# All projection weights are cast to bf16 in DRAM first, on GpSimd's queue, and loaded from there

## The chip, the cores and the metric

The kernel runs on the 8 cores of one Trainium2 chip, each core on one sequence of the batch with the same program and no exchange between cores. The time is in device microseconds, of the slowest core; the median of several executions is compared.

## The reference

A decoder layer with two groups of heads, for `x` of 8 × 4096 × 1024 in f32. All of the work is set by two matrices: `w_in` (1024 × 6144) and `w_out` (2048 × 1024).

```python
xn = rms_norm(h, ln_g)
proj = jnp.einsum('bsd,de->bse', xn, w_in)
b_gate, c_gate, x_conv, g_conv, x_lru, g_lru = jnp.split(proj, splits, axis=-1)
y_conv = short_conv_mixer(b_gate, c_gate, x_conv, conv_w)          # causal, width 3
y_conv = headwise_rms_norm(y_conv, N_CONV_HEADS, conv_out_g) * jax.nn.silu(g_conv)
y_lru = rg_lru_mixer(x_lru, lru_conv_w, lru_conv_b, w_a, b_a, w_i, b_i, lam)  # width 4, gates, scan
y_lru = headwise_rms_norm(y_lru, N_LRU_HEADS, lru_out_g) * jax.nn.silu(g_lru)
h = h + jnp.einsum('bse,ed->bsd', jnp.concatenate([y_conv, y_lru], -1), w_out)
return rms_norm(h, final_g)
```

## The kernel before

A core takes its sequence in 8 stages `n` of 512 positions (`TC`). In a stage eight groups `j` follow one another. A group has 128 columns of each of the six parts of the projection, so six projections of 8 matmuls (L430) with 1.57 MB of bf16 weights. `conv_chunk` takes four of the parts through the short convolution, `lru_chunk` two through the recurrence: two gate matmuls (L524, L529), a scan (L551), a norm (L559). The results go to `yT`, and `out_tile` multiplies them by `w_out` (L586) in 4 tiles of 128 positions, one stage later. `in_tile` loads a tile of `x`, squares it on ACT (L388), scales it (L395) and transposes it on PE (L403) into `xnT`; the four tiles of stage `n + 1` are worked on during stage `n`.

Weights lie in three buffers `wbuf` (`NWS`), one group each. In DRAM they are f32. `load_group` casts a group on the way into its buffer with a DMA of POOL's queue (only that queue casts) in the first one to three stages (`SPLIT`: groups 0 and 1 once, 2 to 4 twice, 5 to 7 three times), 17 such loads in all. With the last of them it writes the bf16 buffer back to the DRAM scratch `wsc`, and later stages load that on SP's queue, 47 times. `w_out` (f32, 8.4 MB) is cast by POOL's queue in 8 loads into `wout`, which stays on the chip.

What sets the order: the kernel records all operations (`P.add`, and `dma` at L298), and `Prog.schedule` (L65) orders them by a list schedule with durations written by hand. A DMA occupies its issuing engine for 0.1 us (POOL 1.5) and then one common DMA line (`dma_free`) for `nbytes / 220e3` us. The result is one fixed order per engine, with semaphore waits in front; an instruction that waits holds up all behind it on its engine, on SP also all later transfers. The DMA of POOL's queue are in POOL's order with its arithmetic (L489, L537, L548, L568).

The main loop:

```python
for tt in range(4):
    in_tile(tt)
for n in range(NT):
    for j in range(8):
        wslot, parts = load_group(n, j)
        if n == WOUT_N and j < 4: load_wout(j)
        if n + 1 < NT and j < 4: in_tile((n + 1) * 4 + j)
        conv_chunk(n, j, wslot, parts)
        lru_chunk(n, j, wslot, parts)
        ...
```

Of the kernel before, what the change touches and what calls it, by code (L numbers as in the profile page):

```python
# [10 lines left out]
BF16 = mybir.dt.bfloat16  # L11
# [3 lines left out]
ENGS = ("pe", "act", "dve", "pool", "sp")  # L15
# [13 lines left out]
class Prog:  # L29
# [35 lines left out]
    def schedule(self, sync_lat=0.15):  # L65
        ops = self.ops
        n = len(ops)
        succ = [[] for _ in range(n)]
        npred = [0] * n
        for o in ops:  # L70
            npred[o.idx] = len(o.deps)
            for d in o.deps:
                succ[d].append(o.idx)
        eng_free = {e: 0.0 for e in ENGS}
        avail = {e: {} for e in ENGS}
        dma_free = 0.0
        for o in ops:
            o.fin = None
            if npred[o.idx] == 0:
                avail[o.eng][o.idx] = 0.0  # L80
        order = {e: [] for e in ENGS}
        done = 0
        cur_tbl = None
        self.nswitch = 0
        while done < n:
            best = None
            for e in ENGS:
                a = avail[e]
                if not a:
                    continue  # L90
                ef = eng_free[e]
                if e == "act":
                    c = min((max(rt, ef) + (TBL_PEN if (ops[i].tbl is not None and ops[i].tbl != cur_tbl) else 0.0), i)
                            for i, rt in a.items())
                else:
                    c = min((max(rt, ef), i) for i, rt in a.items())
                if best is None or c < best[0]:
                    best = (c, e)
            (st, idx), e = best
            del avail[e][idx]  # L100
# [91 lines left out]
D = 1024  # L192
# [8 lines left out]
SPLIT = (2, 5)  # L201
# [18 lines left out]
def build_program(NT=8, taps=False):  # L220
# [130 lines left out]

    wcount = [0]

    def load_group(n, j):
        slot = wcount[0] % NWS
        wcount[0] += 1
        parts = ["wb%d.%d" % (slot, s) for s in range(6)]
        ready_n = 1 if j < SPLIT[0] else (2 if j < SPLIT[1] else 3)
        cast_load = n < ready_n
        if cast_load:  # L360
            dma("pool", wbuf[slot][:].rearrange("p k e -> p (k e)").rearrange("p (a b) -> p a b", b=2048),
                win_d[j].rearrange("p (a b) -> p a b", b=2048), [], parts, "wb%d" % slot, 128 * 6144 * 4)
            if NT > n + 1 and n == ready_n - 1:
                dma("sp", wsc_d[j], wbuf[slot][:].rearrange("p k e -> p (k e)"), parts, ["wsc%d" % j],
                    "ws%d" % slot, 1572864)
        else:
            dma("sp", wbuf[slot][:].rearrange("p k e -> p (k e)"), wsc_d[j], ["wsc%d" % j], parts,
                "wl%d" % slot, 1572864)
        return slot, parts

    def load_wout(q):
        src = wout_d.rearrange("p (c d) -> p c d", d=D)
        for hh in range(2):
            dma("pool", wout[:, q * 4 + 2 * hh:q * 4 + 2 * hh + 2, :], src[:, q * 4 + 2 * hh:q * 4 + 2 * hh + 2, :], [],
                ["wout%d.%d" % (q, hh)], "wo%d%d" % (q, hh), 1048576)
    WOUTR = ["wout%d.%d" % (q, hh) for q in range(4) for hh in range(2)]
# [312 lines left out]
```

How the kernel before makes its waits and increments, by code:

```python
    def emit(self, handles, sems, get_dma_sem):  # L129
# [33 lines left out]
                        sem = get_dma_sem(p.dma_key)  # L163
                    else:
                        if p.eng == "pe" and e == "pe" and o.kind != "dma":
                            continue
                        key = ("e", p.eng)
                        sem = sems[p.eng]
                    if need.get(key, (None, 0))[1] < p.count:
                        need[key] = (sem, p.count)
                for key, (sem, val) in need.items():
                    if waited.get(key, 0) < val:
                        h.wait_ge(sem, val)
                        waited[key] = val
                        nwait += 1
                inst = o.emit(h)
# [1 line left out]
                    if o.kind == "dma":  # L178
                        inst.then_inc(get_dma_sem(o.dma_key), 16)
                    else:
                        inst.then_inc(sems[e], 1)
        h = handles["sp"]
        fin = {}
        for i in self.final_dma:
            o = ops[i]
            fin[o.dma_key] = max(fin.get(o.dma_key, 0), o.count)
        for k, v in fin.items():
            h.wait_ge(get_dma_sem(k), v)
        self.nwait = nwait
```

## Time and profile before

| | |
|---|---|
| time, median of 3 | 1225.14 us (1225.11 to 1270.79) |
| profiled execution | 1226.19 us; span of its slowest core 1225.2, of the eight cores 1215.1 to 1225.2 |
| PE, PEld busy | 82%, 36% of the span |
| ACT, DVE, POOL busy | 74%, 70%, 42% |
| DMA, POOL's queue (q0) and SP's (q1) | 31.20 MB and 138.12 MB, 15.3% and 31.4% of 16 engines' span |
| DRAM read, written | 171.14 MB, 29.36 MB |

PE and PEld are the matmul and the weight-load side of TensorE, DVE is VectorE, ACT ScalarE, POOL GpSimd, SP the engine that only issues DMAs (SPq is its queue). A busy PE is not a PE at its peak. An arrow `<-` after an idle time names what ended it. In rows on DMA, a record is one packet as the profiler noted it; the bytes of a record are those written. Rows of the trace are of the slowest core, core 1.

### The profile page before, as it was taken

What the parts mean: (1) busy time and instruction counts of PE and PEld (TensorE: products, weight loads), DVE (VectorE), ACT (ScalarE), POOL (GpSimd) and SP (SyncE); (2) the same over time, 40 slices, a digit from 0 to 9 for tenths busy, and PEclk for the clock granted to TensorE, in tenths of its full rate; (3) what the DMA queues carried; (4) which work ended last, traced back from release to release, by engine and by line L of the source; (5) the groups of instructions that cost most, each with busy time, mean ns of one, the idle gap of its engine ahead of it and who ended that gap; (6) DMA issues with size and microseconds to landing.
All of it is one profiled execution on the core that took longest, in us unless ns stands there. A gap on an engine that the chain in (4) does not pass through costs nothing.

```text
span 1225.2 us, 16558 instructions; the slowest of 8 cores (1215.1 to 1225.2 us)
## 1 busy us (share of the span) xinstructions
PE 1007.1 (82%) x4616; PEld 441.6 (36%) x4616; DVE 853.5 (70%) x1123; ACT 901.3 (74%) x1284; POOL 514.9 (42%) x681
## 2 busy tenths in 40 slices
PE   0671689888988998888998898888889889999927
PEld 0230233333433443333333433333334333344403
DVE  1463388886677677877687777877787777678723
ACT  1475478788787678878788788878888787788841
POOL 3233145554446345444444444434354434345420
PEclk9985799999999999999999999999999999999969
DMA  9995855975352963443243333443343233332002
GB/s 194 204 221 103 162 129 146 193 161 128 147 198 45 258 188 138 155 172 131 93 172 138 131 113 135 155 172 103 122 155 135 89 121 129 130 138 87 35 35 103
DMA packets 28438, 170.36 MB, mean 139 GB/s; under 512 B 5422, under 2 KB 5550, under 8 KB 19132
## 3 DMA queue, kind: packets, MB, share of 16 engines
q1 hardware_dynamic: 22636, 138.12, 31.4%
q0 software_dynamic: 5712, 31.20, 15.3%
q8 instruction: 38, 0.62, 0.2%
q14 instruction: 52, 0.43, 0.1%
HBM read 171.14 MB, written 29.36 MB: 164 GB/s over the span
## 4 chain that ended last, share of the span: by engine, by line
PE 27%; DVE 22%; issue 19%; ACT 19%; POOL 7%; DMA 3%; DVEq 1%; SPq 0%; ACTq 0%; POOLq 0%
PE ps L430 17%; PE ps L586 7%; DVE l L516 6%; DVE l L551 5%; POOL l L548 3%; DMA xin<-x 2%; DVE l L565 2%; ACT L535 1%; POOL yT L568 1%; DVE l L512 1%; DVE cB L474 1%; ACT l L535 1%; ACT l L502 1%; POOL l L537 1%; DMA wbuf<-w_in_r 1%
## 5 line engine op out<-in xcount | busy, mean ns | idle before, releaser
L430 PE MATMUL ps<-xnT,wbuf 128*128 128x512 bf16 x3072 | 713.3, 386 | 19.4 <-DMA wbuf<-w_in_r 10.5
L430 PEld LDWEIGHTS ps<-xnT,wbuf 128*128 128x128 bf16 x3072 | 302.8, 99 | 381.1 <-issue 48.9
L586 PE MATMUL ps<-wout,yT 128*128 128x512 bf16 x1024 | 231.7, 381 | 5.7 <-POOL yT L568 4.9
L516 DVE SCALAR_TENSOR_TENSOR l<-l,PAR 128x512 f32<-128x512 f32 x192 | 170.6, 889 | 17.8 <-DVE l L516 0.5
L586 PEld LDWEIGHTS ps<-wout,yT 128*128 128x128 bf16 x1024 | 100.4, 98 | 126.0 <-issue 9.8
L537 POOL TENSOR_TENSOR l<-l 128x512 f32<-128x512 f32 x64 | 70.5, 1102 | 159.1 <-ACT l L535 159.0
L548 POOL TENSOR_TENSOR l<-l 128x512 f32<-128x512 f32 x64 | 88.9, 1389 | 111.9 <-DVE l L545 76.4
L568 POOL TENSOR_TENSOR yT<-l 128x512 bf16<-128x512 f32 x64 | 87.0, 1360 | 87.1 <-DVE l L565 76.9
L551 DVE TENSOR_TENSOR_SCAN l<-l,HS 128x512 f32<-128x512 f32 x64 | 88.0, 1375 | 50.8 <-POOL l L548 50.8
L557 ACT ACTIVATE lH<-l 128x512 bf16<-128x512 f32 x64 | 40.3, 629 | 101.4 <-DVE l L551 96.0
L489 POOL TENSOR_TENSOR yT<-cB,cSG 128x512 bf16<-128x512 f32 x64 | 89.9, 1405 | 57.6 <-DVE cB L486 34.1
L565 DVE SCALAR_TENSOR_TENSOR l<-l,PAR 128x512 f32<-128x512 f32 x64 | 52.8, 825 | 38.2 <-ACT l L563 38.2
L477 ACT ACTIVATE cY<-cB 128x512 bf16<-128x512 f32 x64 | 40.0, 626 | 49.9 <-DVE cB L474 49.9
L559 PE MATMUL ps<-lH,blk 128*128 128x512 bf16 x64 | 25.6, 400 | 53.8 <-ACT lH L557 51.0
L512 DVE TENSOR_SCALAR l<-l,PAR 128x512 f32<-128x512 f32 x64 | 39.1, 611 | 41.8 <-ACT l L502 41.7
L465 DVE SCALAR_TENSOR_TENSOR cB<-cA,PAR,cB 128x512 f32<-128x512 f32 x64 | 63.8, 997 | 5.9 <-DVE cB L463 0.6
L453 DVE TENSOR_TENSOR cA<-ps,cB 128x512 f32<-128x512 f32 x64 | 43.7, 684 | 31.8 <-PE ps L430 24.9
L403 PE MATMUL ps<-idb,xn 128*128 128x128 bf16 x256 | 22.3, 238 | 53.0 <-DVE xn L395 44.6
L591 DVE TENSOR_TENSOR xr<-ps,xr 128x512 f32<-128x512 f32 x64 | 43.7, 683 | 26.7 <-PE ps L586 26.4
L524 PE MATMUL ps<-lUB,gw 128*128 128x512 bf16 x64 | 24.5, 383 | 42.2 <-DVE lUB L522 38.5
L445 ACT ACTIVATE cB<-ps 128x512 f32<-128x512 f32 x64 | 37.6, 587 | 29.2 <-PE ps L430 29.2
L602 DVE SCALAR_TENSOR_TENSOR xr<-xr,sto,fgb 128x1024 f32<-128x1024 f32 x32 | 41.9, 1310 | 24.4 <-POOL sto L600 24.4
(75 smaller groups left out, 1475.8 us busy)
## 6 DMA issues: line engine op xcount, KB each, us to landing
wbuf<-wsc SPq DMA_DIRECT2D x47, 1536.0 KB, 6.5
wbuf<-w_in_r POOLq DMA_DIRECT2D x17, 1536.0 KB, 15.5
xr<-x SPq DMA_DIRECT2D x33, 512.0 KB, 5.8
out<-xr SPq DMA_DIRECT2D x32, 512.0 KB, 2.7
xin<-x SPq DMA_DIRECT2D x31, 512.0 KB, 8.0
wsc<-wbuf SPq DMA_DIRECT2D x8, 1536.0 KB, 8.8
wout<-w_out_r POOLq DMA_DIRECT2D x8, 512.0 KB, 57.8
lng<-ln_g SPq DMA_DIRECT2D x1, 512.0 KB, 16.1
```

Source lines behind the costliest of these rows:

```text
L430: last = h.matmul(bank[b], lhsT=wbuf[wslot][:, k, col0:col0 + 128], rhs=xnT[ns][:, k, :], start=(k == 0), stop=(k == NK - 1))
L453: P.add("dve", lambda h: h.tensor_tensor(out=A[:, 2:TC + 2], in0=bank[b_c], in1=Bt[:], op=ALU.mult), reads=["ps%d" % b_c, rB], writes=[rA] ...
L465: P.add("dve", lambda h: h.scalar_tensor_tensor(out=Bt[:], in0=A[:, 1:TC + 1], scalar=pw(1), in1=Bt[:], op0=ALU.mult, op1=ALU.add), reads= ...
L489: P.add("pool", lambda h: h.tensor_tensor(out=yT[ys][:, j, :], in0=Bt[:], in1=SG[:], op=ALU.mult), reads=[rB, rSG], writes=["yT%d.%d" % (y ...
L512: P.add("dve", lambda h: h.tensor_scalar(out=T2[:], in0=T1[:, 3:TC + 3], scalar1=pw(6), scalar2=pw(7), op0=ALU.mult, op1=ALU.add), reads=[ ...
L516: P.add(eng, (lambda h, k=k: h.scalar_tensor_tensor(out=T2[:], in0=T1[:, 3 - k:TC + 3 - k], scalar=pw(6 - k), in1=T2[:], op0=ALU.mult, op1 ...
L537: P.add("pool", lambda h: h.tensor_tensor(out=T1[:, 0:TC], in0=T3[:], in1=T3[:], op=ALU.mult), reads=[r3], writes=[r1, r1h], dur=T_POOL_TT)
L548: P.add("pool", lambda h: h.tensor_tensor(out=T4[:], in0=T4[:], in1=T1[:, 0:TC], op=ALU.mult), reads=[r4, r1, r1h], writes=[r4], dur=T_POO ...
L551: P.add("dve", lambda h: h.tensor_tensor_scan(out=T2[:], data0=T3[:], data1=T4[:], initial=HS[:, j:j + 1], op0=ALU.mult, op1=ALU.add), rea ...
L565: P.add("dve", lambda h: h.scalar_tensor_tensor(out=T2[:], in0=T2[:], scalar=pw(12), in1=T4[:], op0=ALU.mult, op1=ALU.mult), reads=[r2, r4 ...
L568: P.add("pool", lambda h: h.tensor_tensor(out=yT[ys][:, 8 + j, :], in0=T2[:], in1=T5[:], op=ALU.mult), reads=[r2, r5], writes=["yT%d.%d" % ...
L586: last = h.matmul(bank[b], lhsT=yT[ys][:, c, tt * 128:(tt + 1) * 128], rhs=wout[:, c, half * 512:(half + 1) * 512], start=(c == 0), stop=( ...
```

## The change

A new function `precast_weights` runs once, after the first four `in_tile`. It issues 12 DMAs on POOL's queue that go from DRAM to DRAM and cast on the way: the eight groups of `w_in` into `wsc`, then `w_out` in four quarters into a new scratch `wosc`. `load_group` loads every group from `wsc` on SP's queue, in every stage, and nothing is written back any more; `load_wout` loads the four quarters from `wosc` on SP's queue. The scheduler gets one DMA line for each issuing engine in place of the common one.

```diff
-        dma_free = 0.0
+        dma_free = {e: 0.0 for e in ENGS}
...
-                t0 = max(st + o.dur, dma_free)
-                dma_free = t0 + o.lat
+                t0 = max(st + o.dur, dma_free[e])
+                dma_free[e] = t0 + o.lat
...
+    wosc_d = dr("wosc", [128, 16 * D], BF16, kind="Internal")
...
+    def precast_weights():
+        for j in range(8):
+            dma("pool", wsc_d[j].rearrange("p (a b) -> p a b", b=2048), win_d[j].rearrange("p (a b) -> p a b", b=2048),
+                [], ["wsc%d" % j], "pc%d" % j, 128 * 6144 * 6)
+        for q in range(4):
+            dma("pool", wosc_d[:, q * 4096:(q + 1) * 4096].rearrange("p (a b) -> p a b", b=2048),
+                wout_d[:, q * 4096:(q + 1) * 4096].rearrange("p (a b) -> p a b", b=2048),
+                [], ["wosc%d" % q], "pco%d" % q, 128 * 4096 * 6)
+
     def load_group(n, j):
         slot = wcount[0] % NWS
         wcount[0] += 1
         parts = ["wb%d.%d" % (slot, s) for s in range(6)]
-        ready_n = 1 if j < SPLIT[0] else (2 if j < SPLIT[1] else 3)
-        cast_load = n < ready_n
-        if cast_load:
-            dma("pool", wbuf[slot][:].rearrange("p k e -> p (k e)").rearrange("p (a b) -> p a b", b=2048),
-                win_d[j].rearrange("p (a b) -> p a b", b=2048), [], parts, "wb%d" % slot, 128 * 6144 * 4)
-            if NT > n + 1 and n == ready_n - 1:
-                dma("sp", wsc_d[j], wbuf[slot][:].rearrange("p k e -> p (k e)"), parts, ["wsc%d" % j],
-                    "ws%d" % slot, 1572864)
-        else:
-            dma("sp", wbuf[slot][:].rearrange("p k e -> p (k e)"), wsc_d[j], ["wsc%d" % j], parts,
-                "wl%d" % slot, 1572864)
+        dma("sp", wbuf[slot][:].rearrange("p k e -> p (k e)"), wsc_d[j], ["wsc%d" % j], parts,
+            "wl%d" % slot, 1572864)
         return slot, parts
...
+        dma("sp", wout[:, q * 4:(q + 1) * 4, :].rearrange("p c d -> p (c d)"), wosc_d[:, q * 4096:(q + 1) * 4096],
+            ["wosc%d" % q], ["wout%d" % q], "wo%d" % q, 1048576)
+    WOUTR = ["wout%d" % q for q in range(4)]
...
     for tt in range(4):
         in_tile(tt)
+    precast_weights()
```

The order moves on every engine. In the built program a cast of `w_in` stands as one DMA of 48 rows of 16384 elements, since both of its sides are contiguous in DRAM (`wsc<-w_in_r 48x16384`); on POOL the twelve casts stand among the first tiles' small operations, ahead of all arithmetic of the groups. Line numbers of the changed kernel are one off (L299 is L300, L430 is L429).

First SP, from the first prefetches of tiles of `x` on; `xin` and `xr` are buffers of such tiles, `d_...` the semaphores of DMAs, `s_...` those of engines. Before:

```order
L299 DMA xin0<-x 128x1024 [waits d_xin0,s_act,s_dve]
L299 DMA xin1<-x 128x1024 [waits d_xin1,s_act,s_dve]
L299 DMA xin2<-x 128x1024 [waits s_act,s_dve,d_xin2]
L299 DMA xr1<-x 128x1024 [waits s_dve,d_xrl1,s_act]
L299 DMA wsc<-wbuf0 128x6144 [waits d_wb0]
L299 DMA wsc<-wbuf1 128x6144 [waits d_wb1]
L299 DMA xin0<-x 128x1024 [waits s_act,s_dve,d_xin0]
```

and now:

```order
L300 DMA xin0<-x 128x1024 [waits d_xin0,s_act,s_dve]
L300 DMA xin1<-x 128x1024 [waits d_xin1,s_act,s_dve]
L300 DMA xin2<-x 128x1024 [waits s_act,s_dve,d_xin2]
L300 DMA xr1<-x 128x1024 [waits s_dve,d_xrl1,s_act]
L300 DMA wbuf0<-wsc 128x6144 [waits d_pc0]
L300 DMA xin0<-x 128x1024 [waits d_xin0,s_act,s_dve]
L300 DMA xin1<-x 128x1024 [waits d_xin1,s_act,s_dve]
L300 DMA xin2<-x 128x1024 [waits d_xin2,s_act,s_dve]
L300 DMA wbuf1<-wsc 128x6144 [waits d_pc1]
L300 DMA xin0<-x 128x1024 [waits d_xin0,s_act,s_dve]
L300 DMA wbuf2<-wsc 128x6144 [waits d_pc2]
```

The load of weight buffer 0 now has the place of a write-back, behind tiles 4 to 6 and a residual tile, and the load of buffer 1 stands behind tiles 7 to 9.

Then PE in stage 0, at a group and the beginning of the next (`L479` or `L478` is the norm of the convolution branch, `L524` and `L529`, or `L523` and `L528`, are the gates). Before, from group 3:

```order
L430 MATMUL ps<-xnT0,wbuf0 128x512 [waits d_wb0]
L430 MATMUL ps<-xnT0,wbuf0 128x512 x31
L430 MATMUL ps<-xnT0,wbuf0 128x512 [waits s_act]
L430 MATMUL ps<-xnT0,wbuf0 128x512 x7
L479 MATMUL ps<-cY21,ones 128x512 [waits s_act]
L430 MATMUL ps<-xnT0,wbuf0 128x512 [waits s_dve]
L430 MATMUL ps<-xnT0,wbuf0 128x512 x7
L430 MATMUL ps<-xnT0,wbuf1 128x512 [waits d_wb1]
L430 MATMUL ps<-xnT0,wbuf1 128x512 x7
L524 MATMUL ps<-lUB0,gw 128x512 [waits s_dve,s_act]
L430 MATMUL ps<-xnT0,wbuf1 128x512 x8
L529 MATMUL ps<-lUB0,gw 128x512 [waits s_act]
```

and now, from group 0 (groups 1 to 6 keep both gates in this place):

```order
L429 MATMUL ps<-xnT0,wbuf0 128x512 [waits d_wl0]
L429 MATMUL ps<-xnT0,wbuf0 128x512 x31
L429 MATMUL ps<-xnT0,wbuf0 128x512 [waits s_act]
L429 MATMUL ps<-xnT0,wbuf0 128x512 x7
L429 MATMUL ps<-xnT0,wbuf0 128x512 [waits s_dve]
L429 MATMUL ps<-xnT0,wbuf0 128x512 x7
L478 MATMUL ps<-cY20,ones 128x512 [waits s_act]
L523 MATMUL ps<-lUB0,gw 128x512 [waits s_dve,d_gw00,d_gw01,d_gw10,d_gw11,s_act]
L528 MATMUL ps<-lUB0,gw 128x512 [waits s_act]
L429 MATMUL ps<-xnT0,wbuf1 128x512 [waits d_wl1]
```

Both gates of a group now stand ahead of the next group's first projection, where before they lay among two or three of its projections.

Last ACT, at the first evacuations of group 0 (`L445` or `L444` copies the first projection, `L460` or `L459` is the SiLU of the third; `L388` or `L387` squares a tile of `x`). Before:

```order
L445 ACTIVATE cB0<-ps 128x512 [waits s_pe]
L460 ACTIVATE cSG0<-ps 128x512 [waits s_pe]
L477 ACTIVATE cY20<-cB0 128x512 [waits s_dve]
L502 ACTIVATE l1_0<-ps 128x512 [waits s_pe]
L481 ACTIVATE cA0<-ps,epsb 128x512 [waits s_pool,s_pe]
```

and now:

```order
L444 ACTIVATE cB0<-ps 128x512 [waits s_pe]
L387 ACTIVATE junk,sti1<-xin0 128x1024 [waits s_act,d_xin0,s_dve]
L387 ACTIVATE junk,sti0<-xin1 128x1024 [waits s_act,s_dve,d_xin1]
L459 ACTIVATE cSG0<-ps 128x512 [waits s_pe]
L387 ACTIVATE junk,sti1<-xin2 128x1024 [waits d_xin2,s_act,s_dve]
L476 ACTIVATE cY20<-cB0 128x512 [waits s_dve]
```

The squares of tiles 7, 8 and 9 now stand between the evacuations of group 0, and each waits for its tile.

## Rows read from the trace of the kernel before

**Rows 1.** Busy tenths in 40 slices of 30.6 us: PE, and the DMA engines.

```profile
PE   0671689888988998888998898888889889999927
...
DMA  9995855975352963443243333443343233332002
```

**Rows 2.** Timeline of ACT: start us, us; first evacuations of groups 0, 1, 3, 7, 8, 24, 32.

```profile
43.95 0.60 ACT L445 ACTIVATE cB<-ps 128x512 f32<-128x512 f32 x1 [11.31 <-PE ps L430]
63.62 0.58 ACT L445 ACTIVATE cB<-ps 128x512 f32<-128x512 f32 x1
135.63 0.60 ACT L445 ACTIVATE cB<-ps 128x512 f32<-128x512 f32 x1 [17.05 <-PE ps L430]
188.98 0.60 ACT L445 ACTIVATE cB<-ps 128x512 f32<-128x512 f32 x1
203.64 0.59 ACT L445 ACTIVATE cB<-ps 128x512 f32<-128x512 f32 x1
484.42 0.58 ACT L445 ACTIVATE cB<-ps 128x512 f32<-128x512 f32 x1
623.61 0.58 ACT L445 ACTIVATE cB<-ps 128x512 f32<-128x512 f32 x1
```

**Rows 3.** Timeline of PE: group 0, group 3, and 40 matmuls of stage 1.

```profile
40.28 11.30 PE L430 MATMUL ps<-xnT,wbuf 128*128 128x512 bf16 x40 [1.05 <-DVE xnT L407]
...
131.96 11.54 PE L430 MATMUL ps<-xnT,wbuf 128*128 128x512 bf16 x40 [10.47 <-DMA wbuf<-w_in_r]
...
306.03 8.79 PE L430 MATMUL ps<-xnT,wbuf 128*128 128x512 bf16 x40
```

**Rows 4.** Timeline of POOL: the fourth casting load, and the next two.

```profile
87.23 0.62 POOL L299 DMA_DIRECT2D wbuf<-w_in_r  x1 [1.32 <-PE ps L403]
...
117.10 1.15 POOL L299 DMA_DIRECT2D wbuf<-w_in_r  x2
```

**Rows 5.** DMA queues, 5 to 10 and 10 to 15 us: records, MB, share.

```profile
q0 software_dynamic: 48, 0.59, 81.1%
q1 hardware_dynamic: 41, 0.17, 16.0%
...
q0 software_dynamic: 55, 0.68, 76.6%
q1 hardware_dynamic: 52, 0.21, 26.4%
```

**Rows 6.** DMA queues, 40 to 60 us.

```profile
q0 software_dynamic: 429, 2.56, 75.5%
q1 hardware_dynamic: 419, 1.56, 24.5%
```

**Rows 7.** Timeline of SP: prefetched tiles, a residual tile, the write-backs.

```profile
28.22 7.88 SPq L299 DMA_DIRECT2D xin<-x  x3
37.65 0.33 SPq L299 DMA_DIRECT2D xr<-x  x1
38.08 13.52 SPq L299 DMA_DIRECT2D wsc<-wbuf  x2
```

**Rows 8.** DMA issues, 20 to 40 us: KB each, us from issue to landing.

```profile
wsc<-wbuf SPq DMA_DIRECT2D x1, 1536.0 KB, 42.8
```

**Rows 9.** DMA queue, 198 to 212 us: one casting load alone.

```profile
q0 software_dynamic: 144, 1.57, 58.7%
```

**Rows 10.** DMA queues, 20 to 25 us: `gw` beside tiles of `x`.

```profile
q1 hardware_dynamic: 414, 1.51, 91.9%
q0 software_dynamic: 413, 0.05, 15.6%
```

**Rows 11.** Timelines of ACT and PE: group 0 from SiLU's table to its last gate.

```profile
48.22 1.28 ACT L460 ACT_TABLE_LOAD   x1 [3.67 <-PE ps L430]
...
58.37 0.38 PE L529 MATMUL ps<-lUB,gw 128*128 128x512 bf16 x1 [0.93 <-ACT l L526]
```

More of the change, by code:

```diff
@@ L357, in load_group @@
         parts = ["wb%d.%d" % (slot, s) for s in range(6)]
-        ready_n = 1 if j < SPLIT[0] else (2 if j < SPLIT[1] else 3)
-        cast_load = n < ready_n
-        if cast_load:
-            dma("pool", wbuf[slot][:].rearrange("p k e -> p (k e)").rearrange("p (a b) -> p a b", b=2048),
-                win_d[j].rearrange("p (a b) -> p a b", b=2048), [], parts, "wb%d" % slot, 128 * 6144 * 4)
-            if NT > n + 1 and n == ready_n - 1:
-                dma("sp", wsc_d[j], wbuf[slot][:].rearrange("p k e -> p (k e)"), parts, ["wsc%d" % j],
-                    "ws%d" % slot, 1572864)
-        else:
-            dma("sp", wbuf[slot][:].rearrange("p k e -> p (k e)"), wsc_d[j], ["wsc%d" % j], parts,
-                "wl%d" % slot, 1572864)
+        dma("sp", wbuf[slot][:].rearrange("p k e -> p (k e)"), wsc_d[j], ["wsc%d" % j], parts,
+            "wl%d" % slot, 1572864)
         return slot, parts
     def load_wout(q):
[L372 to L376, printed above, removed]
+        dma("sp", wout[:, q * 4:(q + 1) * 4, :].rearrange("p c d -> p (c d)"), wosc_d[:, q * 4096:(q + 1) * 4096],
+            ["wosc%d" % q], ["wout%d" % q], "wo%d" % q, 1048576)
+    WOUTR = ["wout%d" % q for q in range(4)]
     def in_tile(g):
```

## The prediction, as it was recorded before the changed kernel ran

> **What bounds the kernel now.** I read the slices of the span first [rows 1]: from the sixth slice on PE is busy eight or nine tenths and the DMA engines in most slices two to five, so DMA does not set the pace there. The first four slices are the other way round: the DMA engines stand at 9 9 9 5 while PE has 0 6 7 1. The evacuations of the first projection of each group (L445) date the stages [rows 2]: group 0 at 43.95 us, stage 1 at 203.64, stage 3 at 484.42, stage 4 at 623.61. A stage that is under way takes 623.61 − 484.42 = 139.2 us; stages 1 and 2 together take 280.8, that is 2.4 more than two of those; stage 0 takes 159.7 although it has no output tiles. So what can be won or lost lies in stage 0 and ahead of it, and everything behind follows at 139.2 us a stage. In stage 0 the timeline of PE shows groups 0 to 2 from 40.28 us and group 3 at 131.96 [rows 3]. POOL issues the casting load of buffer 2 (group 5) at 87.23 and those of group 3 and 4 only at 117.10 [rows 4], behind its own arithmetic. That hole of about 40 us is what the change takes away: casts that stand in POOL's order.
>
> **What it adds and moves.** All 17 casting weight loads and 8 casting loads of `wout` go, and so do the 8 write-backs. In their place are 12 casts from DRAM to DRAM, issued by POOL before any real work, and every weight load (64, not 47) and four loads of `wout` are on SP. In bytes that is less for POOL's queue than before (16.8 MB of bf16 against 30.9), but all of it now comes at once, and it is written to DRAM. Group 0 needs its cast, then a load from DRAM that stands in SP's order behind tiles 4 to 6 of `x` and one residual tile. Before, that slot was a write-back for which nobody was waiting.
>
> **How two queues share the engines.** From 5 to 15 us both queues have work. In the two windows POOL's queue (q0) gets 48 and 55 records, SP's (q1) 41 and 52 [rows 5]; from 40 to 60 us it is 429 and 419 [rows 6]. Record for record, then, although one of q0 in the first window is 0.59 MB / 48 = 12.3 KB and one of q1 4 KB. A record of q0 is a whole row of the cast there: 24 KB read, 12 KB written. In the changed kernel the cast of a group has 48 rows of 16384 elements, three per engine, each 64 KB read and 32 KB written. If a turn stays a row, SP's queue gets one record of 4 or 12 KB per 64 KB row. That is the term on which all rests. Before, it already showed in small: the write-back issued at 38.08 landed 42.8 us later [rows 7, 8].
>
> **Price of a turn.** A 24 KB row took 16 × 10 × 0.789 / 103 = 1.22 us in [rows 5]; alone it took 16 × 14 × 0.587 / 128 = 1.03 us (128 rows among the 144 records) [rows 9]. By bytes read a 64 KB row is 64/24 of that: 2.75 to 3.25 us. The trace has no copy from DRAM to DRAM. If the written bytes count in DRAM like the read ones (96 KB for 64), the upper end is 3.25 × 1.5 = 4.9 us. Nothing excludes either end; I take the middle, 3.8 us: the rows at the start of the span, where these casts now run, are the dearer ones. A row of `w_out` (16 KB read) is a quarter, 0.95 us. The Trainium skill (HBM Reference, Specifications) gives a core about 358 GB/s when both cores of a pair stream. By it a turn of 16 rows, 1.57 MB of traffic, costs 4.4 us and the sum below is some 19 us longer; against it stands that the lone cast read 3.15 MB in 8.2 us, 384 GB/s [rows 9]. For SP's records I take 0.3 us for 4 KB beside a cast (0.19 beside the small records of `gw` [rows 10]) and 0.56 for 12 KB (three times 0.245 × 20 × 16 / 419 = 0.19 [rows 6]).
>
> **The sum, up to group 1.** Per engine:
> - Cast 0 from 5 us: 3 turns of 3.8 + 0.3 = 12.3, to 17.3 us. Of the 48 records of `lng`, `fgb` and tiles 0 to 3, 45 are left; they go one for one beside the small records of `gw`, 26 of each in 5 us [rows 10]: 8.7 us, to 26. The rest of `gw` ends at about 29. So tiles 0 to 3 come about when they came before.
> - From 29 us: casts 1 to 7, 21 rows. SP's tiles 4 to 6, a residual tile and then weight buffer 0 are issued from 28.22 to 38 us [rows 7]: 32 records of 4 KB and 8 of 12 KB. 21 turns of 4.1 = 86 us, to 115.
> - Then the casts of `w_out`, 32 rows: 11 turns of 0.95 + 0.3 and 8 of 0.95 + 0.56 = 25.8 us. Weight buffer 0 lands at 141 us and group 0 starts, against 40.28.
> - 13 turns are left for tiles 7 and 8, 16 us, to 157. The rest of tile 8, tile 9 and weight buffer 1 go alone: 3 + 8 records at 0.3 and 8 at 0.56, 8 us, to 165.
> - ACT now has the squares of tiles 7 and 8 between the first two evacuations of group 0. Tile 8 is there at 158. From the table load of the second evacuation to the end of the last gate matmul took 48.22 to 58.75 = 10.5 us [rows 11], so group 1 starts at 158 + 1 + 10.5 = 170 us and its first evacuation, 3.7 us behind the start as at 131.96 [rows 2, 3], is at 173.5.
>
> **The sum, to the end.** PE's new order has the two gate matmuls of a group ahead of the next group's projections all through stage 0. Before, only group 0 stood like that: 63.62 − 43.95 = 19.7 us from first evacuation to first evacuation [rows 2], of which 11.30 − 8.79 = 2.5 us are the slow first 40 matmuls [rows 3]. I take 17.2 us a group; groups 3 to 7 of before, in their mixed order, took (188.98 − 135.63) / 4 = 13.3, the lower bound. Seven of 17.2 are 120, so stage 1 begins at 294, 90 us later than 203.64. Stages 1 and 2 lose the 2.4 us. POOL issues 13 DMAs fewer (0.6 us each in [rows 4]); its idle time covers them and they count nothing, and uncovered they are worth 8 us. 1226.2 us (the profiled execution's own time, 1 us above its span and above the median of the three) + 90 − 2 − 1 to come to the median = **1313 us**.
>
> Its own range: at 2.75 us a row, 3 + 21 rows lose 1.05 each and 32 a quarter of that, −33; at 4.9, +35; at 13.3 us a group, 7 × 3.9 = −27. That is 1253 to 1348.
>
> **Rivals.**
> - *Turns finer than a row.* If the engines change queues inside a row, SP gets half of their time: half of 1.56 MB / (0.245 × 20 us) = 318 GB/s [rows 6], 159. The 3.1 MB of two `x` tiles, the residual tile and buffer 0 outstanding at 38 us take 20, group 0 starts at 58, evacuates at 62, and the next 3.1 MB take as long as a group. Eight groups of 17.2 lead to 199: −4 − 2, **1219 us**, no change; even with rows at 4.9 us the last cast is in by 29 + 7 × (14.7 + 4.5 + 2.4) = 180 us, and group 7 is due at 62 + 7 × 17.2 = 182. Against it stand the equal counts of [rows 5, 6] at 12.3 KB a record. The Trainium skill (DMA: Bandwidth & Descriptors, SWDGE vs HWDGE vs iDMA) calls a packet, the boundary at which an engine changes queues, preferably at most 4096 B, by which this rival would hold; the trace speaks against that for rows of 12.3 KB, and no row shows one of 32 KB.
> - *Faster.* The hole before group 3 closes, SP is not held (group 0 evacuates at 62 as above), and the new order runs stage 0 at 13.3 us a group: 62 + 8 × 13.3 = 168, −35 − 2: **1188 us**. It decides below (203.6 − 24.5 + 2 − 62) / 8 = 14.9 us a group. For it: the hole is real, and POOL's arithmetic no longer stands before a load. Against it: the gates that stand ahead of each next group, and all the counts above.
> - *Casts at the lone price, turns of rows*: the forecast's lower end, still over 2% slower.
>
> **Chances.** Turns of rows (slower) 0.64; finer turns 0.24 (same 0.23, slower 0.01); faster 0.12 (faster 0.11, same 0.01). About 2% is what a measurement of this kernel can tell from no change. That makes faster 0.11, same 0.24, slower 0.65. The range: below 1212 lie the faster rival and a little of the finer turns, above 1348 the forecast with both prices at their worst, 0.19 in all. The likeliest case's own range is 1253 to 1348.
>
> **What would show it.** In the changed profile: q0 and q1 with equal counts of records up to the end of the casts; group 0's first matmul at 110 to 175 us, waiting for buffer 0; tile 4's load landing late; group-to-group evacuations in stage 0 near 17 us from group 1 on; stages 3 to 6 at 139 us. First matmul near 55 us, with q1 moving far more records than q0, would make it wrong at the turn; a first matmul near 140 with a time near 1250 would make it wrong at the pitch. Casts that end well before 120 us would show that the price by bytes read is too high.

## The result and the profile after

The changed kernel takes 1376.93 us (median of 8, 1373.86 to 1377.82) beside 1227.04 us for the kernel before on the same chip (median of 7): a ratio of 1.1218, 95% interval 1.1205 to 1.1232. Slower was the right direction, but the time lies 29 us above the upper end of the range and 64 us above the value. (One execution of the kernel before and one each in experiments 2, 7, 9 and 10 was disturbed, with a lower clock and a longer time on some cores; these are left out.)

First the slices, PE and the DMA engines, 40 of 34.3 us, core 0 as in all rows of this kernel:

```profile
PE   0000045766889988889888988888898989889937
...
DMA  9999963124453244334433433333433323333002
```

In [rows 1] the DMA engines stand at 9 for three slices of 30.6 us; now it is five of 34.3, and PE has next to nothing in them. The page's groups name the waits (busy time, mean ns, then the idle time ahead of the group and what ended most of it):

```profile
L429 PE MATMUL ps<-xnT,wbuf 128*128 128x512 bf16 x3007 | 713.7, 389 | 74.1 <-DMA wbuf<-wsc 56.3
...
L387 ACT ACTIVATE junk<-xin 128x1024 bf16<-128x1024 f32 x31 | 32.6, 1053 | 149.6 <-DMA xin<-x 148.4
```

TensorE waited 56.3 us for weights, ACT 148.4 us for tiles of `x`. The timeline of ACT dates the stages as [rows 2] does (start us, us): groups 0, 1 and 8 (stage 1), then stages 3 and 4.

```profile
182.66 0.60 ACT L444 ACTIVATE cB<-ps 128x512 f32<-128x512 f32 x1 [28.83 <-PE ps L429]
215.23 0.58 ACT L444 ACTIVATE cB<-ps 128x512 f32<-128x512 f32 x1
356.51 0.60 ACT L444 ACTIVATE cB<-ps 128x512 f32<-128x512 f32 x1
633.25 0.58 ACT L444 ACTIVATE cB<-ps 128x512 f32<-128x512 f32 x1
772.02 0.58 ACT L444 ACTIVATE cB<-ps 128x512 f32<-128x512 f32 x1
```

Stage 1 begins at 356.5 us against 203.6, 153 us later, and that is all of the loss: stages 1 and 2 take 276.7 us (280.8 before), a later one 138.8 (139.2). Of the 153 us, 151.6 are there at group 1 (215.2 against 63.6).

On PE, tile 4, group 0 and group 1 (start, us; the bracket is the idle time ahead and what ended it):

```profile
121.92 1.01 PE L402 MATMUL ps<-idb,xn 128*128 128x128 bf16 x8 [79.88 <-DVE xn L394]
179.23 0.58 PE L429 MATMUL ps<-xnT,wbuf 128*128 128x512 bf16 x1 [56.30 <-DMA wbuf<-wsc]
...
209.91 4.89 PE L429 MATMUL ps<-xnT,wbuf 128*128 128x512 bf16 x15 [0.22 <-issue]
```

and the two queues (records, MB, share of 16 engines) from 60 to 80 us:

```profile
q0 software_dynamic: 94, 2.10, 93.1%
q1 hardware_dynamic: 95, 0.33, 7.1%
```

One for one, as in [rows 5, 6], though a row's record of q0 now has 32 KB (64 of its 94 records are rows, the rest have 4 bytes). From 100 to 120 us it is 81 and 82, from 140 to 160 us 201 and 201. The 2.10 MB are 64 rows, so a row takes 20 × 16 × 0.931 / 64 = 4.66 us. The load of weight buffer 0 on SP's queue was issued at 45.01 us and landed 134.1 us later; its counterpart in [rows 7, 8] took 42.8.

```profile
45.01 1.36 SPq L300 DMA_DIRECT2D wbuf<-wsc  x1
...
wbuf<-wsc SPq DMA_DIRECT2D x1, 1536.0 KB, 134.1
```

### The profile page after: what moved, and what is told of

Read it like the earlier page. It is cut to its first block, busy times and chain, and to the rows that moved or that the text cites. A ratio compares the mean times of both kernels' runs of the same rounds, so it can differ in the third digit from the quotient of the medians.

```text
span 1372.8 us, 16477 instructions; the slowest of 8 cores (1369.3 to 1372.8 us)
## 1 busy us (share of the span) xinstructions
PE 1007.3 (73%) x4524; PEld 442.6 (32%) x4616; DVE 852.8 (62%) x1123; ACT 917.0 (67%) x1294; POOL 502.6 (37%) x668
## 4 chain that ended last, share of the span: by engine, by line
PE 22%; DVE 19%; ACT 19%; issue 17%; another core or an unknown queue 11%; POOL 7%; DMA 2%; DVEq 1%; SPq 0%; ACTq 0%; POOLq 0%
PE ps L429 14%; PE ps L585 6%; DVE l L515 6%; DVE l L550 4%; POOL l L547 3%; DMA xr<-x 2%; DVE l L511 2%; ACT L534 1%; POOL l L536 1%; ACT lH L556 1%; ACT l L525 1%; ACT l L534 1%; DVE l L564 1%; DVE cB L473 1%
## 5 line engine op out<-in xcount | busy, mean ns | idle before, releaser
L429 PE MATMUL ps<-xnT,wbuf 128*128 128x512 bf16 x3007 | 713.7, 389 | 74.1 <-DMA wbuf<-wsc 56.3
L429 PEld LDWEIGHTS ps<-xnT,wbuf 128*128 128x128 bf16 x3072 | 303.9, 100 | 434.1 <-issue 105.3
L387 ACT ACTIVATE junk<-xin 128x1024 bf16<-128x1024 f32 x31 | 32.6, 1053 | 149.6 <-DMA xin<-x 148.4
L389 DVE TENSOR_SCALAR sti<-sti 128x1 f32<-128x1 f32 x32 | 4.7, 148 | 168.3 <-ACT junk L387 168.3
L392 POOL TENSOR_TENSOR sti<-sti,mhalf 128x1 f32<-128x1 f32 x32 | 25.1, 784 | 198.9 <-DVE sti L389 197.0
L558 PE MATMUL ps<-lH,blk 128*128 128x512 bf16 x63 | 24.3, 386 | 58.1 <-ACT lH L556 57.8
L464 DVE SCALAR_TENSOR_TENSOR cB<-cA,PAR,cB 128x512 f32<-128x512 f32 x64 | 60.1, 940 | 6.7 <-DVE cB L462 1.1
L444 ACT ACTIVATE cB<-ps 128x512 f32<-128x512 f32 x64 | 37.4, 585 | 34.8 <-PE ps L429 33.5
```

Of the source, the lines that this page charges most:

```text
L429: last = h.matmul(bank[b], lhsT=wbuf[wslot][:, k, col0:col0 + 128], rhs=xnT[ns][:, k, :], start=(k == 0), stop=(k == NK - 1))
L464: P.add("dve", lambda h: h.scalar_tensor_tensor(out=Bt[:], in0=A[:, 1:TC + 1], scalar=pw(1), in1=Bt[:], op0=ALU.mult, op1=ALU.add), reads= ...
```

## Experiments

Two theories went in. Theory A: the start of group 0 is set by turns of whole rows, each as dear as its read and written bytes together. Theory P: the pitch of stage 0 (20.2 us from group to group after group 1) is set by the new fixed order. Rivals: the rows have nothing to do with it, or bandwidth makes the pitch.

**1. Rows of 24 KB.**

```diff
-            dma("pool", wsc_d[j].rearrange("p (a b) -> p a b", b=2048), win_d[j].rearrange("p (a b) -> p a b", b=2048),
+            dma("pool", wsc_d[j].rearrange("(r q) e -> q r e", q=16), win_d[j].rearrange("(r q) e -> q r e", q=16),
```

> The changed kernel with the casts of w_in issued as rows of 6144 elements (24 KB read, 12 KB written) instead of 16384 (64 and 32 KB); bytes, order and everything else as they are. Theory A (a turn of the two queues is one whole row, whatever its size, and a row costs its read and written bytes): from 60 to 100 us of the changed kernel a 64 KB row took 20 x 16 x 0.933 / 64 = 4.66 us, so a 24 KB row takes 4.66 x 24 / 64 = 1.75 us. SP's 40 records ahead of group 0 (32 of 4 KB, 8 of 12 KB, 14 us in all) then cost 40 x 1.75 + 14 = 84 us from about 31 us on: first matmul of group 0 near 115 us instead of 179, stage 1 some 60 us earlier, total about 1315 us. If only the read bytes cost, a row takes 1.03 to 1.22 us as in the kernel before, and group 0 starts near 90 us, total about 1290. Theory B (the rows have nothing to do with it: buffer 0 is late because of its place behind the tiles of x, or because the casts take the bandwidth as such): group 0 starts within 15 us of 179 and the total is within 15 us of 1376.

1358.7 us (1.1064, 1.0982 to 1.1145). The queues from 80 to 100 us, then group 0 on PE and what follows it (core 3):

```profile
q0 software_dynamic: 181, 1.97, 83.5%
q1 hardware_dynamic: 179, 0.66, 16.9%
```

```profile
130.99 11.61 PE L429 MATMUL ps<-xnT,wbuf 128*128 128x512 bf16 x40 [47.15 <-DMA wbuf<-wsc]
148.97 3.57 PE L429 MATMUL ps<-xnT,wbuf 128*128 128x512 bf16 x8 [6.38 <-DVE cA L452]
174.47 0.58 PE L478 MATMUL ps<-cY,ones 128*128 128x512 bf16 x1 [21.93 <-ACT cY L476]
```

Again one for one. 1.97 MB are 160 rows, 20 × 16 × 0.835 / 160 = 1.67 us each, close to the 1.75 expected from all bytes and far from the 1.03 to 1.22 that a row of the same 24 KB took on its way into the chip. Group 0 comes 48 us earlier, not 64; stage 1 begins 22 us earlier (334.5 us) and the total gains only 18, because group 0 now stands 22 us behind ACT, which waits for tiles 7 to 9 in front of three squares (11.9, 15.1 and 6.6 us, L387 <-DMA xin): they still pay turns beside the casts.

**2. Rows of 8 KB.**

```diff
-            dma("pool", wsc_d[j].rearrange("p (a b) -> p a b", b=2048), win_d[j].rearrange("p (a b) -> p a b", b=2048),
+            dma("pool", wsc_d[j].rearrange("(r q) (a b) -> q a r b", q=16, b=2048),
+                win_d[j].rearrange("(r q) (a b) -> q a r b", q=16, b=2048),
```

> The changed kernel with the casts of w_in issued as rows of 2048 elements (8 KB read, 4 KB written); all else as it is. Theory A (turn = row, price by all bytes): a row takes 4.66 / 8 = 0.58 us, SP's 40 records cost 40 x 0.58 + 14 = 37 us from 31 us on: group 0 starts at 68 to 75 us, group 1 near 100, and with the pitch of 20.2 us of the changed kernel stage 1 begins near 245 us (now 356), total about 1265 us. The prediction's rival of finer turns put group 0 at 58 us and the total at 1219. Theory B (rows do not matter): group 0 within 15 us of 179, total within 15 us of 1376. The number of records per 20 us on the two queues should again be equal as long as both have work.

1311.2 us beside 1228.6. The queues from 60 to 80 us, and group 0 (core 5, lines one up):

```profile
q0 software_dynamic: 375, 1.47, 58.0%
q1 hardware_dynamic: 359, 2.23, 43.6%
```

```profile
86.29 12.52 PE L430 MATMUL ps<-xnT,wbuf 128*128 128x512 bf16 x48 [19.89 <-DMA wbuf<-wsc]
```

359 rows (1.47 MB) at 20 × 16 × 0.58 / 359 = 0.52 us. So 64, 24 and 8 KB rows cost 4.66, 1.67 and 0.52 us, near enough in proportion, and both queues still get equal counts. Theory A holds at all three sizes, with group 0 some 11 to 18 us later than its sum. But stage 1 begins at 287.7 us, not 245: groups 1 to 4 come 23 to 37 us apart, waiting mostly for tiles (from 90 to 288 us ACT waits 33.7 us for them and PE 5.7 for weights). Smaller rows do not end the casts of `w_in` earlier: the last row begins at 185 us, against 148 in the changed kernel.

**3. The plan, with group 0 left alone.**

```diff
-                [], ["wsc%d" % j], "pc%d" % j, 128 * 6144 * 6)
+                [], ["wsc%d" % j], "pc%d" % j, 128 * 6144 * (6 if j == 0 else 3))
...
-                [], ["wosc%d" % q], "pco%d" % q, 128 * 4096 * 6)
+                [], ["wosc%d" % q], "pco%d" % q, 128 * 4096 * 3)
```

> The changed kernel with other durations for the scheduler alone: the casts of groups 1 to 7 and of w_out stand in its plan with half the time. Same DMAs, same rows, same order on SP up to the load of weight buffer 1, other order of the groups on TensorE (gates among the next group's projections, as in the kernel before). Theory P (the pitch of 20.2 us a group in stage 0 comes from the fixed order, made for weights that come every 21 us): group 0 still starts near 179 and group 1 near 205 to 215 us, but the first evacuations then follow each 13 to 15 us, stage 1 begins near 313 us instead of 356, total about 1335 us. Theory W (the pitch comes from the weights or from bandwidth while the casts of w_out run): the pitch stays at 19 to 21 us and the total within 10 us of 1376.

1322.0 us (1.0765, 1.0718 to 1.0812). ACT's evacuations of group 1 and of stage 1 (core 3):

```profile
209.47 0.60 ACT L444 ACTIVATE cB<-ps 128x512 f32<-128x512 f32 x1 [2.47 <-PE ps L429]
...
303.01 0.60 ACT L444 ACTIVATE cB<-ps 128x512 f32<-128x512 f32 x1
```

(303.0 − 209.5) / 7 = 13.4 us a group, with the same DMAs (in the same order on SP up to the load of buffer 1): theory P. One group of each kernel, of the changed one first (us, busy us of PE, PEld, DVE, ACT, POOL, granted clock, DMA share, GB/s):

```profile
304.40:324.70 20.30, 13.44 (x52) 5.43 (x52) 9.80 (x14) 14.43 (x21) 6.04 (x9) 0.92 0.41 154
```

```profile
222.20:235.00 12.80, 11.83 (x61) 5.47 (x60) 11.02 (x13) 12.02 (x18) 7.58 (x10) 1.00 0.23 96
```

PE stands still 6.9 us of 20.3 there and 1.0 of 12.8 here; neither the DMA engines nor another engine is full in either. The granted clock, 2.4 GHz here throughout, was at a mean of 0.92 with the gaps. In the changed kernel that group's gaps are 1.06, 1.65, 2.13 and 1.97 us in front of the norms and gates (L558, L478, L523, L528), which stand directly behind the work that they need. From group 1 to stage 1 PE waits 47 us there in all, and none of it for weights.

**4. The scheduler's lines alone.** The kernel before with the first hunk of the diff and nothing else.

```diff
-        dma_free = 0.0
+        dma_free = {e: 0.0 for e in ENGS}
```

> The kernel before with only the scheduler's part of the change: one DMA line for each issuing engine in its plan. The weights are still cast on the way into their buffers. It separates the plan from the DMAs. Theory (the loss is in the DMAs of the first 180 us): within 25 us of the kernel before, 1200 to 1250 us. Rival (a good part of the loss is the new plan itself, whatever the DMAs do): 1260 us or more, with a pitch of 17 us and more per group in stage 0.

1251.0 us (1.0193, 1.0158 to 1.0227). In the kernel before, 22 us come from this edit alone, at the edge of what the theory allowed: the plan puts tile 4's transposes (the line of PE) ahead of group 0. How much of it the changed kernel pays was not tried. Evacuation of group 0 and of stages 1 and 3 (core 6), 63.8 us against 43.95, 219.1 against 203.6, 507.0 against 484.4:

```profile
52.10 1.01 PE L403 MATMUL ps<-idb,xn 128*128 128x128 bf16 x8 [14.30 <-DVE xnT L407]
...
63.75 0.58 ACT L445 ACTIVATE cB<-ps 128x512 f32<-128x512 f32 x1
219.08 0.58 ACT L445 ACTIVATE cB<-ps 128x512 f32<-128x512 f32 x1
507.00 0.58 ACT L445 ACTIVATE cB<-ps 128x512 f32<-128x512 f32 x1
```

**5. Both corrections.** The rows of experiment 2, and 3 in place of 6 in all casts' planned bytes (`128 * 6144 * 3`, `128 * 4096 * 3`).

```diff
-                [], ["wsc%d" % j], "pc%d" % j, 128 * 6144 * 6)
+                [], ["wsc%d" % j], "pc%d" % j, 128 * 6144 * 3)
```

> The changed kernel with both corrections: casts of w_in as rows of 2048 elements (8 KB read, 4 KB written), and half the time for all casts in the scheduler's plan, which puts the gates back among the next group's projections and the load of weight buffer 0 on SP behind one tile of x instead of three tiles and a residual tile. Theory (two independent terms, turns of whole rows and a fixed order made for late weights): group 0 waits for 16 turns of 0.52 us plus SP's own 7 us from about 34 us on and starts at 50 to 60 us. Then the casts set the pace: 192 rows of 0.52 us an engine, with about 45 us of SP's records between them, put the last cast of w_in at 165 to 175 us, stage 1 at 185 to 205 us (356 in the changed kernel), total 1205 to 1235 us, about the kernel before. If the terms do not add (another resource holds stage 0), stage 1 begins after 230 us and the total is above 1250 us.

1277.4 us (1.0416, 1.0358 to 1.0474). Group 0 starts at 66.4 us, but stage 1 at 260.0: the terms do not add. The first 220 us (columns as in experiment 3), one wait of ACT, and SP (core 1, line L388 one up):

```profile
0.00:220.00 220.00, 82.00 (x351) 36.44 (x352) 68.03 (x98) 66.83 (x100) 45.31 (x77) 0.83 0.98 169
```

```profile
189.64 1.06 ACT L388 ACTIVATE junk<-xin 128x1024 bf16<-128x1024 f32 x1 [33.46 <-DMA xin<-x]
```

```profile
91.28 68.78 SPq L300 DMA_DIRECT2D wbuf<-wsc  x4
```

The DMA engines are busy 98% of 220 us. A group costs 3.15 MB read and 1.57 written for the cast and 1.57 read again, twice the 3.15 of a straight cast. And SP, in its fixed order, waits from 91 to 160 us to issue four weight loads, each for its cast, while the tile that ACT wants stands behind them. The run does not separate the two: traffic or SP's order.

**6. A version from what was seen.** The kernel before, not the changed one, with the scheduler's lines of experiment 4 and these edits.

```diff
-SPLIT = (2, 5)
+SPLIT = (0, 4)
...
-                win_d[j].rearrange("p (a b) -> p a b", b=2048), [], parts, "wb%d" % slot, 128 * 6144 * 4)
+                win_d[j].rearrange("p (a b) -> p a b", b=2048), [], parts, "wb%d" % slot, 128 * 6144 * 2)
...
-            dma("pool", wout[:, q * 4 + 2 * hh:q * 4 + 2 * hh + 2, :], src[:, q * 4 + 2 * hh:q * 4 + 2 * hh + 2, :], [],
+            dma("pool", wout[:, q * 4 + 2 * hh:q * 4 + 2 * hh + 2, :], src[:, q * 4 + 2 * hh:q * 4 + 2 * hh + 2, :], ["yT0.11"],
```

> Not the change, but the kernel before, put together by what the runs showed: all eight groups of stage 0 are cast straight into their buffers and nothing is written back in stage 0 (groups 0 to 3 are written back in stage 1, 4 to 7 in stage 2), the casts of w_out are issued after most of stage 0, and the scheduler plans a casting load with half its time and one DMA line for each engine. Theory: a straight cast reads 3.15 MB in 8 to 10 us, less than the 13.3 us that a group takes in the mixed order, so nothing holds stage 0: group 0 evacuates near 45 us, stage 1 begins at 45 + 8 x 13.4 = 152 us instead of 204, total about 1175 us. Rival: POOL's arithmetic ahead of each casting load, or the added casts in stages 1 and 2, take it back: total 1200 us or more.

1217.0 us (0.9910, 0.9894 to 0.9926): a little faster than both kernels, but 42 us above the 1175 expected and above the rival's 1200. Evacuations of group 0 and of stages 1 and 2 (core 3):

```profile
57.89 0.58 ACT L445 ACTIVATE cB<-ps 128x512 f32<-128x512 f32 x1
170.63 0.58 ACT L445 ACTIVATE cB<-ps 128x512 f32<-128x512 f32 x1
334.39 0.57 ACT L445 ACTIVATE cB<-ps 128x512 f32<-128x512 f32 x1
```

Stage 0 takes 112.7 us (159.7 before), so straight casts keep up. Stage 1 takes 163.8 (130.3 before), so the rival holds; which of its two causes, POOL's arithmetic or the added casts, made it is not separated here.

**7. Place on SP.** The changed kernel with 3 for 6 in every cast, the cast of group 0 too; its effect beyond experiment 3 is that buffer 0 stands behind one tile.

```diff
-                [], ["wsc%d" % j], "pc%d" % j, 128 * 6144 * (6 if j == 0 else 3))
+                [], ["wsc%d" % j], "pc%d" % j, 128 * 6144 * 3)
```

> The changed kernel with half the time for all casts in the scheduler's plan (in the run before this one of the kind the cast of group 0 kept its time): rows of 64 KB as in the change, but the load of weight buffer 0 on SP now behind one tile of x instead of three and a residual tile. Theory (the place in SP's order counts one whole row a record): 16 turns of 5.0 us instead of 40 from about 31 us on, so group 0 starts near 112 us instead of 179; buffer 1 is still behind four more tiles, 5 turns beside rows of w_in and 35 beside rows of w_out of 1.2 us, so group 1 starts near 185 us; then 13.4 us a group, stage 1 near 283 us, total about 1302 us. Rival: the load of buffer 0 waits for something else than its turns (its cast, or bandwidth): group 0 within 15 us of 179.

1321.8 us (1302 expected). On PE (core 6):

```profile
123.31 0.59 PE L429 MATMUL ps<-xnT,wbuf 128*128 128x512 bf16 x1 [34.69 <-DMA wbuf<-wsc]
...
156.50 3.57 PE L429 MATMUL ps<-xnT,wbuf 128*128 128x512 bf16 x8 [21.95 <-DVE cA L452]
188.42 0.59 PE L478 MATMUL ps<-cY,ones 128*128 128x512 bf16 x1 [28.35 <-ACT cY L476]
```

Group 0 starts 56 us earlier (67 expected), so the place counts as the theory says. Nothing of it is kept: group 0 then stands 22 and 28 us behind evacuations that follow the squares of late tiles (ACT waits 26.3, 9.4 and 19.1 us for them), group 1 evacuates at 203.5 and stage 1 begins at 300.3, as in experiment 3.

**8. One constant of the kernel before.**

```diff
-SPLIT = (2, 5)
+SPLIT = (0, 4)
```

> The kernel before with one constant changed: SPLIT (0, 4) instead of (2, 5), so that groups 0 and 1 are not written back in stage 0 and groups 0 to 3 are cast twice, 4 to 7 three times. Theory (the hole before group 3 is made by the write-backs: buffers 0 and 1 are free only when their write-back has landed 42.8 us after its issue, and the plan puts the next casts behind that): group 3 starts near 100 us instead of 132, stage 1 some 20 to 35 us earlier, total 1190 to 1210 us. Rival (the hole is POOL's own order, casts behind its arithmetic, or the casts of w_out that run then): group 3 stays within 10 us of 132 and the total within 15 us of 1226.

1253.7 us (1.0209, 1.0193 to 1.0225), a miss. Group 3, then stages 1 and 2, and PE's two largest waits from 120 to 210 us (us, times, longest; core 5):

```profile
118.29 0.60 ACT L445 ACTIVATE cB<-ps 128x512 f32<-128x512 f32 x1 [1.95 <-PE ps L430]
210.20 0.60 ACT L445 ACTIVATE cB<-ps 128x512 f32<-128x512 f32 x1 [0.22 <-PE ps L430]
370.58 0.58 ACT L445 ACTIVATE cB<-ps 128x512 f32<-128x512 f32 x1
```

```profile
PE ps L524 <- DVE lUB L522: 9.4, 3, 5.8
PE ps L559 <- ACT lH L557: 6.1, 2, 5.5
```

The hole before group 3 shrinks by 17 us (evacuation at 118.3, 135.6 before), so the write-backs, or the order planned around them, made a part of it, but groups 4 to 7 spread out and stage 1 takes 160 us. From 120 to 220 us the casting queue moves one cast per 20 us with 40 to 44% of the engines: the engines have room. PE waits 25.8 us from 120 to 210 us, all of it in front of norms and gates and none for a cast. So it is again the fixed order, here planned for casts of 14.3 us (128 × 6144 × 4 / 220e3), that spaces the groups, and neither bandwidth nor a late cast; this is read from the rows and was not tried by itself.

**9 and 10. Write-backs late in stage 0.** Experiment 6 with another rule for which groups are cast again in stage 1.

```diff
-        ready_n = 1 if j < SPLIT[0] else (2 if j < SPLIT[1] else 3)
+        ready_n = 2 if j < 3 else 1
```

> The kernel of the straight casts once more, with the write-backs placed by what it showed: groups 3 to 7 are written back in stage 0 and groups 0 to 2 in stage 1, so 11 casting loads in all instead of 20 (17 in the kernel before, 8 casts to DRAM in the changed kernel). There stage 0 took 113 us from first to first evacuation, but stage 1 took 164 us with eight casts, four write-backs and the casts of w_out in it. Theory (traffic of casts in stage 1 took the gain back): stage 1 begins near 172 us as there, takes 140 to 150 us, stage 3 begins near 455 us (484 before), total 1190 to 1205 us. Rival (the write-backs in stage 0 open the hole before group 3 again, as they hold a buffer until they have landed): stage 0 takes 135 us or more and the total is above 1212 us.

1242.6 us (1.0104, 1.0083 to 1.0125), a miss: the total is the rival's, stage 0 takes 133 us on the slowest core and stage 1 170. In stage 1 PE waits for the cast of group 2, which POOL issues behind most casts of `w_out` (core 3):

```profile
237.12 3.57 PE L430 MATMUL ps<-xnT,wbuf 128*128 128x512 bf16 x8 [16.87 <-DMA wbuf<-w_in_r]
```

With `j < 2` that cast is gone:

> As the run before, but group 2 is written back in stage 0 too (10 casting loads). Theory: one cast less in stage 1 is worth up to 8 us there, and a write-back issued near 40 us, when the queues are still full, holds buffer 2 for group 5: within 8 us of the run before, either way, 1185 to 1212 us. Rival: the early write-back opens a hole of 10 us or more before group 5 and the total is over 1212 us.

1206.1 us (0.9823, 0.9808 to 0.9838), the fastest of all. Group 0 and stages 1 and 2 (core 7): stage 1 takes 142 us, stage 0 119.6.

```profile
61.07 0.58 ACT L445 ACTIVATE cB<-ps 128x512 f32<-128x512 f32 x1
180.64 0.60 ACT L445 ACTIVATE cB<-ps 128x512 f32<-128x512 f32 x1 [0.96 <-POOL yT L489]
322.78 0.60 ACT L445 ACTIVATE cB<-ps 128x512 f32<-128x512 f32 x1
```

The two differ by one cast and its plan; "within 8 us" was wrong by 28.

**11 and 12. The casts of `w_out` later.** In experiment 5 (first) and in the changed kernel itself (second) they are issued only when group 3 of stage 0 is through; the second keeps SP's order by a longer planned issue of the other casts.

```diff
-                [], ["wosc%d" % q], "pco%d" % q, 128 * 4096 * 3)
+                ["yT0.11"], ["wosc%d" % q], "pco%d" % q, 128 * 4096 * 3)
```

> The changed kernel with small rows and the faster plan, as measured at 1277 us, and the casts of w_out issued only when group 3 of stage 0 is through, not right behind those of w_in. Theory V (the volume through the engines bounds it now: they were busy 98% of the first 220 us, and w_out's 12.6 MB read and written in DRAM are about 37 us of that): stage 1 begins 10 to 25 us earlier than 260 us, total 1250 to 1267 us. Rival (SP's fixed order holds it, where loads of weight buffers wait for casts ahead of the tiles of x): stage 1 stays within 6 us of 260 and the total within 8 us of 1277.

1273.9 us (1.0373, 1.0355 to 1.0392). Stages 1 and 2 (core 0, lines three up):

```profile
238.88 0.59 ACT L447 ACTIVATE cB<-ps 128x512 f32<-128x512 f32 x1
...
392.57 0.60 ACT L447 ACTIVATE cB<-ps 128x512 f32<-128x512 f32 x1
```

Stage 1 begins 21 us earlier than in experiment 5, as theory V has it, and takes 154 us instead of 139.5; the total is the rival's (within 8 us of 1277). The work is moved, not saved.

> The changed kernel with the four casts of w_out issued when group 3 of stage 0 is through instead of right behind the casts of w_in; rows of 64 KB and SP's order as in the change. Theory (once the casts of w_in are through, near 138 us, SP's remaining records still pay a turn beside rows of w_out, and that is 25 to 35 us of group 0's wait): without them the rest of SP's records go alone at 0.2 to 0.56 us, group 0 starts at 145 to 155 us instead of 179 and group 1 near 178 instead of 210; with the old pitch of 20 us stage 1 begins near 325 us, total about 1347 us. Rival (the casts of w_in alone make the wait, or the deferred casts give it back in stage 1): group 0 within 10 us of 179, or stage 1 early but stages 1 and 2 longer by as much, total within 10 us of 1376.

1349.7 us (1.0994, 1.0935 to 1.1053). The queues from 120 to 140 and 140 to 160 us, and group 0 (core 1, line three up):

```profile
q0 software_dynamic: 70, 1.57, 68.7%
q1 hardware_dynamic: 205, 1.08, 21.5%
...
q1 hardware_dynamic: 712, 4.25, 63.9%
q0 software_dynamic: 9, 0.13, 3.9%
```

```profile
152.76 12.40 PE L432 MATMUL ps<-xnT,wbuf 128*128 128x512 bf16 x48 [28.17 <-DMA wbuf<-wsc]
```

All but a few rows of the casts of `w_in` are through before 140 us; behind them SP's queue goes from 205 to 712 records in 20 us. Group 0 at 152.8 (145 to 155 expected), stage 1 at 326.6 (325), total 2.7 us from the sum. So the casts of `w_out` were 26 us of group 0's wait.

## Why the prediction was right in direction and too low

**Right.** Turns of whole rows: equal counts at 32, 12 and 4 KB a record, and experiments 1, 2, 7 and 12 move group 0 as turns do. Buffer 0 in the place of a harmless write-back is where group 0 is lost. Tiles late, then evacuations behind their squares: seen once a faster buffer uncovers it. The rival of finer turns falls by the counts. The Trainium skill (DMA: Bandwidth & Descriptors, SWDGE vs HWDGE vs iDMA) calls a packet, the boundary at which an engine changes queues, preferably at most 4096 B; here a record of 32 KB was served whole. Stages from 1 on: 276.7 and 138.8 us, predicted 278.4 and 139.2.

**Too low, in three terms.** Stage 1 begins at 356.5 us, not 294: 62 us.
- *Price of a turn.* "I take the middle, 3.8 us." It was 4.66, near the upper end, which counts the written bytes in full; rows of 24 and 8 KB (experiments 1, 2) fit that too. That it is the written bytes, and not something else in a write to DRAM, was not tried by itself. The 21 turns after the small records took from about 35 to about 138 us, 4.9 each against 4.1: 17 us. That they began at 35 and not 29 (1299 small records on q0 from 30 to 35 us) is another 6. 96 KB × 16 / 4.66 us is 337 GB/s. The Trainium skill (HBM Reference, Specifications) gives a core about 358 GB/s when both cores of a pair stream, from which the prediction had an estimate of 4.4 us; the trace's 337 GB/s lies 6% below it, and its 4.66 us is nearer to 4.4 than to 3.8. (A reading beside the sum is off too: a 4 KB record beside `gw` has 5 × 16 × 0.919 / 414 = 0.18 us in [rows 10], not 0.19; nothing rests on it.)
- *Behind the casts of `w_in`*: 41 us to group 0, from 138 to 179, against 25.8. A row of `w_out` took 1.07 us (mean of its records from 140 to 180 us) where 0.95 was counted, only 2 us in 19 turns. The step that failed is that the sum counted the records of a mean engine: a load has landed when the last of the 16 engines is through. The trace's single records show it. Of the 128 records of 12 KB of buffer 0, half had begun by 156.2 us and 116 by 165; the last began at 177.0, and the load landed at 179. The rows of `w_in` end as unevenly: 378 of 384 had begun by 135 us, the last at 148.4. From 175 to 180 us the profile has

```profile
DMA packets 108, 0.66 MB, mean 131 GB/s; under 512 B 4, under 2 KB 4, under 8 KB 53
...
q0 software_dynamic: 56, 0.44, 78.2%
```

  so 55 records of 8 KB or more, of which 0.44 MB / 8192 = 54 are rows of `w_out` and one is buffer 0's last. Which engine it is, and why it ran so far behind, stays open.
- *The pitch.* 17.2 us was 19.7 less 2.5 "slow first matmuls" [rows 2, 3]. That deduction is the step that failed: the slow matmuls came back in every group that had a gap ahead of each gate. The granted clock was at a mean of 0.84 to 0.92 of 2.4 GHz over groups 3 to 6, and 31 matmuls in a row took 8.7 us where stage 1's rate makes it 31 × 8.79 / 40 = 6.8 [rows 3]:

```profile
318.79 8.72 PE L429 MATMUL ps<-xnT,wbuf 128*128 128x512 bf16 x31
```

  The mean pitch is 20.2, near the 19.7 from which the 2.5 was taken, and 7 × 3.0 = 21 us. It was luck that this is no more: six groups took 21.6 each, and a last one 11.4, as its gates lie among the next projections, which the seven equal groups of the sum did not foresee. Experiment 3 shows that the order makes the pitch, 13.4 with the other.

The range let the pitch only fall (to 13.3) and gave the wait behind the casts no play except by the price of a row, so the time lies above it. The first two make group 0 start 38 us late (179.2 against 141); between there and group 1's evacuation (215.2 against 173.5) 3.5 more were lost, and 38 + 3.5 + 21 is the 62.

**What the faster rival missed.** It asked only for a pitch below 14.9 us. Experiments 2, 5 and 11 give the change finer turns, then a better plan too, then a later `w_out` as well, and it stays 6.7, 4.2 and 3.7% slower: with equal turns the last row of `w_in` begins at 185, 201 and 192 us, so a cast takes more than 20 us, beside 8.2 us for a straight cast [rows 9]. The change needs twice the traffic ahead of stage 1, where the DMA engines are busy 98% in experiment 5. That the traffic holds it there is argued, not shown: SP's fixed order, which keeps ACT waiting for tiles, was not changed by itself.

## What to carry to other kernels

Before moving a cast from "DRAM to chip" to "DRAM to DRAM, then load", count its traffic in DRAM, written bytes included, in the stretch where it must run: here it doubled exactly where the DMA engines were already full. A transfer that someone waits for, put behind another queue's long rows, paid here one whole row per record of its own; multiply before anything else. And a scheduler's durations for transfers are part of the kernel: the same DMAs made 1376.9 us with one number and 1322.0 with half of it (experiment 3).

## What the runs showed that was not expected

- A row cast from DRAM to DRAM took 4.66, 1.67 and 0.52 us for 64, 24 and 8 KB read; a 24 KB row into the chip 1.03 to 1.22 [rows 5, 9].
- Two queues got equal counts of records even at 32 KB against 4 KB, so one had 93.1% of the engines' time and the other 7.1%.
- In the profiled execution of experiment 9 the odd cores took 1230.6 to 1242.9 us and the even ones 1222.0 to 1228.1. Its other executions do not repeat this (cores 0 to 3 of one: 1242.1, 1229.5, 1241.4, 1225.8 us), so it is no matter of odd and even: its cores differ by up to 21 us, in changing places. Why was not tried.
